# A two-block transformer step on one core: when the final norm's weights are loaded, and when the first output block is stored

**Profiler page.** One profiled execution on the slowest core, in us unless ns is written; L12 is line 12 of the kernel. 1 busy time (PEld: TensorE's weight loads), 2 busy tenths in 40 slices (PEclk: granted clock), 3 DMA queues, 4 the chain that ended last, 5 costly groups with the idle time before them and its releaser, 6 DMA issues.

```text
span 1507.7 us, 20911 instructions
## 1 busy us (share of the span) xinstructions
PE 1373.3 (91%) x7914; PEld 1050.7 (70%) x7914; DVE 966.4 (64%) x1883; ACT 555.6 (37%) x1008; POOL 564.0 (37%) x383
## 2 busy tenths in 40 slices
PE   9999999999999999999999999988778787787777
PEld 8999999979999999899999866433333333233333
DVE  3888464545688643565553676777676767767655
ACT  4444354424444444555663322221222223222212
POOL 3344446411344444200302244654444444444440
PEclk9999999999999999999999999999998989999999
DMA  6776764213566654235336599999999999999995
GB/s 234 264 266 251 276 243 163 94 47 107 200 254 249 251 195 141 85 115 193 141 112 259 232 422 414 421 421 422 422 422 422 421 422 422 422 422 422 421 421 220
DMA packets 59772, 427.02 MB, mean 283 GB/s; under 512 B 6640, under 2 KB 6960, under 8 KB 8624
## 3 DMA queue, kind: packets, MB, share of 16 engines
q0 software_dynamic: 36864, 268.45, 42.9%
q1 hardware_dynamic: 22176, 156.38, 28.5%
q10 hardware_dynamic: 656, 1.18, 0.2%
HBM read 424.93 MB, written 1.05 MB: 283 GB/s over the span
## 4 chain that ended last, share of the span: by engine, by line
PE 61%; DMA 24%; DVE 8%; issue 3%; ACT 2%; POOL 1%; DVEq 0%; ACTq 0%; POOLq 0%; SPq 0%
DMA rows_x<-in_expert_uv,arena 22%; PE ps L507 10%; PE ps L512 10%; PE ps L508 9%; PE ps L1053 5%; PE ps L1057 5%; PE ps L602 3%; PE ps L603 3%; PE ps L604 3%; PE ps L1009 3%; DMA arena<-in_expert_uv,arena 2%; DVE arena L1648 1%; PE ps L555 1%; DVE rows_x L2054 1%; POOL arena L2213 1%
## 5 line engine op out<-in xcount | busy, mean ns | idle before, releaser
L375 POOL TENSOR_TENSOR wlo<-ring,whi 128x1024 fp32r<-128x1024 f32 x102 | 252.3, 2475 | 443.6 <-ACT whi L1153 443.6
L1153 ACT ACTIVATE whi<-ring 128x1024 fp32r<-128x1024 f32 x220 | 229.5, 1057 | 325.4 <-PE ps L512 169.2
L507 PE MATMUL ps<-nh,whi 128*128 128x256 f32 x1312 | 330.2, 289 | 6.9 <-ACT nh L1171 3.3
L508 PE MATMUL ps<-nh,wlo 128*128 128x256 f32 x1312 | 323.1, 283 | 0.0
L375 DVE TENSOR_TENSOR wlo<-ring,whi 128x1024 fp32r<-128x1024 f32 x118 | 161.5, 1384 | 159.9 <-ACT whi L1153 153.6
L507 PEld LDWEIGHTS ps<-nh,whi 128*128 128x128 f32 x1312 | 251.2, 191 | 12.7 <-issue 5.2
L508 PEld LDWEIGHTS ps<-nh,wlo 128*128 128x128 f32 x1312 | 251.6, 192 | 0.1
L512 PE MATMUL ps<-nl,whi 128*128 128x256 f32 x1312 | 190.6, 285 | 0.0
L512 PEld LDWEIGHTS ps<-nl,whi 128*128 128x128 f32 x1312 | 171.3, 192 | 4.4 <-DVE nl L1586 0.6
L2213 POOL DMA_INDIRECT arena<-in_expert_uv,arena x91 | 104.7, 1150 | 147.0 <-PE ps L1057 106.0
L2054 DVE CUSTOM_DVE_ANT_0 arena<-arena 128x1024 f32<-128x1024 f32 x91 | 111.0, 1223 | 70.0 <-DMA arena<-in_expert_uv,arena 70.0
(11 more groups left out here) (363 smaller groups left out, 2412.6 us busy)
## 6 DMA issues: line engine op xcount, KB each, us to landing
ring<-in_w SPq DMA_DIRECT2D x112, 1024.0 KB, 4.8
arena<-in_wmod SPq DMA_DIRECT2D x24, 1024.0 KB, 4.8
arena<-in_w SPq DMA_DIRECT2D x6, 1024.0 KB, 9.0
small<-in_small SPq DMA_DIRECT2D x2, 938.5 KB, 7.2
arena<-in_expert_uv,arena POOLq DMA_INDIRECT x91, 26.3
rows_w<-in_expert_uv,arena POOLq DMA_INDIRECT x68, 25.3
h<-in_x SPq DMA_DIRECT2D x2, 512.0 KB, 5.9
keys<-in_keys SPq DMA_DIRECT2D x1, 1024.0 KB, 6.8
```

The costliest lines, as they stand in the source:

```text
L375: return v.tensor_tensor(wlo[:, tile % TILES, :], ring[:, tile // 2 % RAW, at:at + TILE], whi[:, tile % TILES, :].bitcast(F32), ALU.subtract)
L507: mm(to, hi[:, k, :], nh[:, k, :], start=(k == 0), stop=False)
L508: mm(to, lo[:, k, :], nh[:, k, :], start=False, stop=False)
L1153: fn(whi[:, tile % TILES, :], ring[:, slot % RAW, at:at + TILE], ACT.Copy).then_inc(S("high_w"), 1)
```

**Old kernel.**

| | us |
|---|---|
| median of 3 runs | 1513.53 (1513.22 to 1514.54) |
| time of the profiled execution | 1509.58 |
| its span | 1507.7 |
| PE, DVE, ACT, POOL busy | 1373.3, 966.4, 555.6, 564.0 |
| share of the span on the chain that ended last: PE, DMA, DVE | 61%, 24%, 8% |
| DMA moved | 427.02 MB, of it 268.45 MB by the gathers (q0) |

**Task.**

```python
def peer_ffn(h, w_query, sub_keys, expert_u, expert_v):
    # scores against two sets of 128 keys, top 16 of each, top 16 of the 256 pairs
    ...
    idx = jnp.take_along_axis(cand_i, sel, axis=-1)
    gates = jax.nn.softmax(top_s, axis=-1).astype(h.dtype)
    def chunk(args):                      # 128 tokens
        xc, ec, wc = args
        u = expert_u[ec]                  # 16 rows of 1024 per head and token
        a = jax.nn.gelu(jnp.einsum('cd,chkd->chk', xc, u), approximate=False) * wc
        return jnp.einsum('chk,chkd->cd', a, expert_v[ec])
    ...

def second_block(...):
    ...
        x = x + gt2[:, None, :] * peer_ffn(h2, peer_w_query[l], peer_sub_keys[l], peer_u[l], peer_v[l])
    return rmsnorm(x, final_g)

def rmsnorm(x, g):
    xf = x.astype(jnp.float32)
    y = xf * lax.rsqrt(jnp.mean(xf * xf, axis=-1, keepdims=True) + EPS)
    return (y * g.astype(jnp.float32)).astype(x.dtype)
```

**Patch.** The load of `final_g` is issued by ScalarE ahead of its first work on the queries, ahead of the first gather, and no longer after the work on the last query. Since `qT` is then in use for the queries, the weights go to `junk`, and the sums of the final norm that lay in `junk` go to `qT`. The store of the first token block, on SyncE, now also waits until the last gather has landed.

```diff
-        gtrow, fgrow = small[:, PH * 512:PH * 512 + D], e["qT"]
+        gtrow, fgrow, gated_row = small[:, PH * 512:PH * 512 + D], e["junk"], e["qT"]
...
             sp.wait_ge(S("out_ready"), 1)
+            landed, n = rows_landed(UNITS * TK - 1)
+            sp.wait_ge(S(landed), n)
             sp.dma_start(out[0:P, :], out_rows[:, 0, :]).then_inc(S("stored"), 16)
...
             act.wait_ge(S("banks_freed"), S_PQ)
+            act.dma_start(fgrow, a["final_g"].partition_broadcast(P).rearrange("p a t -> p (a t)")
+                          ).then_inc(S("final_landed"), 16)
             first_out(0)
...
             scores_out(7)
-            act.dma_start(fgrow, a["final_g"].partition_broadcast(P).rearrange("p a t -> p (a t)")
-                          ).then_inc(S("final_landed"), 16)
             activate(1, 3, 3 * GROUP, GROUP)
...
-            fn(out_rows[:, 1, 0:512], e["junk"][:, 0:512], ACT.Copy, scale=lb[:, 7, 1:2]).then_inc(S("second_ready"), 1)
+            fn(out_rows[:, 1, 0:512], gated_row[:, 0:512], ACT.Copy, scale=lb[:, 7, 1:2]).then_inc(S("second_ready"), 1)
...
-                    own(v.tensor_tensor(e["junk"][:, at], ps[:, 4 + 2 * b + x, :], gtrow[:, at], ALU.mult))
-                    own(v.tensor_tensor(out_rows[:, b, at], e["junk"][:, at], ps[:, 2 * b + x, :], ALU.add))
+                    own(v.tensor_tensor(gated_row[:, at], ps[:, 4 + 2 * b + x, :], gtrow[:, at], ALU.mult))
+                    own(v.tensor_tensor(out_rows[:, b, at], gated_row[:, at], ps[:, 2 * b + x, :], ALU.add))
...
-                own(v.tensor_tensor(e["junk"][:, 0:512], out_rows[:, 1, 0:512], fgrow[:, 0:512], ALU.mult))
+                own(v.tensor_tensor(gated_row[:, 0:512], out_rows[:, 1, 0:512], fgrow[:, 0:512], ALU.mult))
```

**Forecast.** The prediction took the DMA engines, busy throughout from 870 to 1493 us, to set the pace. It took 2.6 us for the two transfers from 1513.5 us, added nothing for their new places, and gave 1510.9 us, range 1509.3 to 1512.8 us.

**After the run.** The kernel needs nearly the same time, 0.18% less.

| | before | after |
|---|---|---|
| median, us | 1511.57 (1509.16 to 1516.69, 18 runs) | 1508.64 (1506.37 to 1512.13, 18 runs) |
| ratio after to before | | 0.9982, 95% interval 0.9975 to 0.9989 |
| time of the profiled execution, us | 1509.58 | 1510.87 |
| its span, us | 1507.7 | 1509.1 |

The change makes the kernel 0.18% faster by the ratio: 2.7 us of 1511.57, and 1.7 to 3.8 us by the interval (the two medians lie 2.93 us apart). The 18 runs of the kernel before include its first three, of 1513.22 to 1514.54 us; the other 15, run beside the changed kernel, have a median of 1510.76 us, 2.1 us above the changed kernel's. Each trace is of a single execution, and the one after is slower than the one before, so spans say nothing here; stretches inside the traces do.

A forecast was written before the change was run, and what follows sets the result against it.

The forecast's parts named there:

- The price of the two transfers: In the gather stage, the load takes 1.32 us and the store 1.29 us of DMA time; 2.6 us off the end.
- both are free in their new places: Load hidden in ScalarE's 1.25 us idle before the queries; store starts near 1494 us, lands near 1502, before 1503.87 us.
- its first term: The whole kernel's time before the change, taken as 1513.5 us, from which 2.6 us was subtracted.
- the move of the scratch areas costs nothing: Swap of the two scratch areas: no cost, the operations being the same.

**Why the size of the gain was right and the predicted time wrong.**

**The main cause.** The kernel is 2.7 us faster (0.18%, interval 0.11% to 0.25%) because two transfers of 0.52 MB no longer run among the gathers. Between the first gathers and the last, the DMA engines are busy without a break (share 1.01, 421 GB/s from 870 to 1486 us), so whatever else they move pushes the last gather back. This was shown by adding more of the same: eight more loads of 1 MB in that stage made the kernel 18.9 us slower (ratio 1.0125, 1.0109 to 1.0140), and eight more stores of 0.52 MB made it 8.8 us slower (1.0058, 1.0036 to 1.0080). Read in the traces, from the first gather's issue to VectorE's last product, that is 20.42 and 9.66 us, so 1.28 us for a load of 512 KB and 1.21 us for the store, 2.49 us for both. With both moved, that stretch took 2.13 us less, and all of it lies ahead of the last landing on the chain that ended last: from there to the last product it was 10.32 us before and 10.33 after. TensorE's granted clock differs little, 0.93 before and 0.94 after from 870 to 1486 us, where the DMA engines move 421 GB/s in both. The Trainium skill, page "DMA: Bandwidth & Descriptors", section "Issuing engines are not separate DMA queues", says that transfers issued by ScalarE, SyncE or GpSimd end up on the same 16 DMA engines and interleave there; these traces agree, since a load from ScalarE and a store from SyncE each displaced GpSimd's gathers by about their bytes.

**The price of the two transfers: right.** The prediction took 1.32 us for the load and 1.29 us for the store from their shares of the engines' time in windows of 15 us, 2.6 us in all or 0.17%. The added transfers give 2.49 us, the change itself 2.7 us or 0.18%. The landing times of 8.0 and 7.7 us would have been the wrong price: most of each is waiting among gathers, and outside the crowd the same transfers land in 3.8 and 2.6 us.

**That both are free in their new places: right, as far as can be measured.** With both transfers left out of the changed kernel the ratio to before was 0.9984 (0.9975 to 0.9994), against 0.9982 with them (medians 1508.89 and 1508.64 us). A remaining cost of much more than 1 us would have shown; a smaller one would not. The load ran in the empty stretch ahead of the gathers; ScalarE's activation of the normalized rows began 13.78 us before the first gather's issue in the trace before and 13.79 us before it in the trace after, so the issue held nothing up. The store began later than predicted, at 1497.39 and not near 1494 us: it waits for the gather that was issued last, while the prediction took the landing on the chain that ended last. That landing was at 1467.47 + 27.40 = 1494.87 us, and the store began 2.5 us after it. It still landed 2.6 us on, near 1500.0 us, ahead of the last product at 1505.20 us.

**The predicted time: wrong, in its first term.** The prediction took 2.6 us from 1513.5 us, the median of three runs of the kernel before, and gave 1510.9 us with a range of 1509.3 to 1512.8 us. The changed kernel took 1508.64 us. Eighteen runs of the kernel before, these three among them, have a median of 1511.57 us, and 27 others 1511.06 us, with single runs from 1509.16 to 1516.69 us; the three lay between 1513.22 and 1514.54 us, all in the upper part. The base was 2.0 us too high, and 1511.57 - 2.6 = 1509.0 us would have been 0.3 us off. A sign of it was on the table: the profiled execution of the same kernel had taken 1509.58 us, 3.6 us under the lowest of the three. The range covered doubt about the gain, and not about the level from which it was taken, though the latter was nearly as large as the gain. Why the first three runs lay high is not known.

**Where the traces differ.** Mostly ahead of the gather stage, as far as one trace of each kernel can tell. The first gather was issued at 845.54 us in the trace before, 849.00 after, 846.07 with the load alone moved, 848.53 with the store alone moved, 845.25 without both transfers, and 846.12 and 845.72 with the added loads and stores, a spread of 3.75 us in code that is the same but for one DMA issue. That issue is not the reason: of the two latest starts one has the early load and one has not. The stage behind it took 658.33 us before and 656.20, 657.34, 657.62 and 657.13 us in the first four of the changed ones. What in the dense part makes the difference stays open.

**What stays open.** The two halves alone gave 0.9994 (0.9985 to 1.0003) for the load and 0.9991 (0.9982 to 1.0000) for the store; that each gives about half of the gain is shown by the added transfers, not by these two runs. The added loads were plain loads of 1 MB of another tensor, and the load that moved broadcasts one row to all partitions: that its price is half of theirs is inferred, with its own 8.8% of 15 us, 1.32 us, in support. That the move of the scratch areas costs nothing was not tried alone.

**What to carry to other kernels.**

Where one stage keeps the DMA engines full, every transfer that can run before or behind it is worth its bytes at the stage's rate, even a small one whose landing nobody waits for; take the price from its share of the engines' time and not from its landing time. For a gain of a few tenths of a per cent, forecast the ratio and treat the level as a second unknown: three runs that agree within 1.3 us may all lie 2 us off. In a trace, compare the stretch from the stage's first issue to its last result and not the span, and expect about 1 us of scatter even there.

**What the runs showed of the hardware beyond that.**

The DMA engines don't finish the gathers together. The last 7.5 us up to the landing on the chain that ended last, in windows of 1.5 us, after (busy time of PE, PEld, DVE, ACT and POOL; then PE's clock, the DMA share and GB/s):

```profile
1487.40:1488.90 1.50, 1.06 (x3) 0.19 (x1) 1.23 (x2) 0.12 (x1) 0.00 (x0) 1.00 0.93 388
1488.90:1490.40 1.50, 0.67 (x2) 0.44 (x3) 0.65 (x2) 0.78 (x3) 0.00 (x0) 1.00 0.38 158
1490.40:1491.90 1.50, 1.50 (x5) 0.62 (x4) 1.03 (x3) 0.37 (x2) 0.00 (x0) 1.00 0.07 27
1491.90:1493.40 1.50, 1.50 (x5) 0.70 (x4) 0.97 (x1) 0.23 (x1) 0.00 (x0) 1.00 0.07 27
1493.40:1494.90 1.50, 1.50 (x5) 0.62 (x4) 0.49 (x4) 0.60 (x2) 0.00 (x0) 1.00 0.07 27
```

For the last 4.5 us before that landing the share is 0.07, about one engine of 16, and 27 GB/s are moved, where the full set moves 421. Since 421 / 16 = 26 GB/s, one engine seems to work off a backlog alone at its full pace. The other kernels show the same, the one without both transfers longest: there the share was 0.11 or less for the last 6 us before the landing, and its gathers moved 1.58 MB in the last 10 us where the changed kernel's moved 2.00; the 0.42 MB are about 1 us at 421 GB/s, an estimate of what the lag cost it against the changed kernel. That stretch is longer than the whole gain of the change. Why one engine lags was not tried.
